# A hybrid conformer and Mamba-2 block in fp32 on 8 cores: feed-forward weights in units of 8 MB over four ring slots, two transfers of each under way

## The chip, the cores and the metric

The kernel runs on the 8 cores of one Trainium2 chip. The metric is the time on the device, in microseconds, of the slowest core. All data is float32, and each core reads all weights from its own copy in device memory (HBM).

## The reference

One layer over 256 positions of width 2048:

```
h   = rmsnorm(x);  P = h @ w_in        # split into conv a, conv gate, z, xBC, dt
u   = silu(layernorm(causal_conv31(a * sigmoid(gate))))
y   = gated_norm(ssd_chunked(silu(causal_conv4(xBC)), softplus(dt + bias)) + D x, z)
x   = x + rmsnorm(concat[u, y] @ w_out)
h   = rmsnorm(x)
f   = (silu(h @ w_gate) * (h @ w_up)) @ w_down      # w_gate, w_up: 2048 x 5632; w_down: 5632 x 2048
x   = x + rmsnorm(f)
```

The part that matters here is the feed-forward product with w_gate and w_up: 92 MB of weights of about 200 MB in all.

## The kernel before

Each core makes 32 of the 256 rows of the output. The first half (the "mix") also works on the rows before its own, up to 256 in all; the output product and the feed-forward work on the 32 own rows alone. So each weight is used for very few rows, and each core streams every weight once.

**The stream.** All weights come through one buffer, `ring`, of 128 partitions by 8 slots of 16 KB (16 MB in all). The list `stream` names the units in the order of their use: 20 units of 2 MB (`glu`, `c`, `block`, `z`; one slot each), 4 units of 4 MB for `w_out`, 24 feed-forward units, 10 units of 4 MB for `w_down`, three of 1 MB (`w_last`) and two of 512 KB (`w_end`). The feed-forward runs in three passes over columns, `PASSES`: 512, 512 and 384 columns of each of four column tiles (`TILES`), gate and up together. `PASS_K` says how many of the 16 blocks of 128 input channels lie in one unit: 2. Such a unit is 4 MB (rows of 32 KB in each partition), or 3 MB (24 KB) in the last pass, and takes two slots.

**Its transfers.** A unit of two slots is fetched by two transfers: even partitions and odd partitions, 64 rows each (the loop over `q`, lines 264 to 268). `part_loaded` has a semaphore for each slot. `must_be_free` gives the last earlier unit that has to be multiplied before a unit may overwrite its slots.

**The queue.** SyncE (SP) issues all of it in order, lines 313 to 321. Ahead of transfer t it waits until transfer t-3 has landed (`FLIGHT` is 3) and until the slots are free (`multiplied`, which TensorE raises after the last matmul of a unit); then it issues the DMA.

**TensorE.** `unit(n, q)` waits for all parts of unit n and returns half q of it. `row_product` (line 939) makes the products with w_out and w_down, line 1007 the feed-forward: for each block of 128 channels, gate and up, four column tiles of 32 output rows run side by side, each fp32 matmul as two instructions. After the first unit of a pass `hid_turn` (line 994) transposes the hidden rows of the pass before. Between w_out and the first feed-forward unit stands a chain over ScalarE, VectorE and TensorE: two norms and a transpose (`row_squares`, `row_root`, `join_sums`, lines 718 to 726). Weights go on arriving during it.

Of the kernel before, what the change touches and what calls it, by code (L numbers as in the profile page):

```python
# [24 lines left out]
P = 128  # L25
# [3 lines left out]
TILES = P // OWN  # L29
# [3 lines left out]
KC = D // P  # L33
# [14 lines left out]
RW = D // TILES  # L48
# [3 lines left out]
PASSES = [(at, min(BANK, FT - at)) for at in range(0, FT, BANK)]  # L52


WIDE, STEP = 8192, 4096
UNIT = -1
SLOTS = 8
SQ_ACT = 1088
FLIGHT = 3
# [14 lines left out]
             + [("c", n) for n in range(C_UNITS)] + [("block", BLOCK_UNITS - 2)] + [("z", n) for n in range(Z_UNITS)]  # L74
             + [("block", BLOCK_UNITS - 1)])
AT = {unit: n for n, unit in enumerate(MIX_ORDER)}
PASS_K = [min(KC, WIDE // (2 * TILES * w)) for _, w in PASSES]

DOWN_ORDER = [j * (FT // P) + (at + b) // P for at, w in PASSES for b in range(0, w, P) for j in range(TILES)]

# [16 lines left out]
def build(nc, x_win, x_own, params, post, w_dt, w_glu, w_c, w_blocks, w_z, w_out, w_ffn, w_down, w_last, w_end, out):  # L97
    ctx = ExitStack()
    with ctx:
# [18 lines left out]
        ring = keep("ring", [P, SLOTS * STEP])  # L118
# [5 lines left out]
        post_rows, _ = sb("post_rows", [TILES, 2, RW], e)  # L124
        seg_rhs, e = sb("seg_rhs", [P, WH, HEADS, OWN], e)
        gate_buf, _ = sb("gate_buf", [P, NB * BANK], e)
        sq_work, e = sb("sq_work", [P, RW], e)
        glu_row, _ = sb("glu_row", [P, NB * BANK], e)
# [6 lines left out]
        c_prod, _ = sb("c_prod", [P, GROUPS, OWN, TAPS4], rows_at)  # L135
        assert e <= place["at"]
        hid_t, e = sb("hid_t", [P, FF // P, OWN], rows_at)
# [33 lines left out]
        turn_by, _ = sb("turn_by", [P, WH, P], turn_at)  # L171
# [75 lines left out]
        stream = [({"glu": w_glu, "c": w_c, "block": w_blocks, "z": w_z}[kind][n], STEP) for kind, n in MIX_ORDER]  # L247
        AT_OUT = len(stream)
        stream += [(w_out[n], WIDE) for n in range(OUT_UNITS)]
        AT_FFN = []  # L250
        for w, (_, width), k in zip(w_ffn, PASSES, PASS_K):
            AT_FFN.append(len(stream))
# [7 lines left out]
        unit_slots, transfers, lap = [], [], [0] * SLOTS  # L260
        turn = 0
        for n, (src, size) in enumerate(stream):
            wide = size > STEP
            turn += turn % 2 if wide else 0
            parts = []
            for q in range(2 if wide else 1):
                slot = (turn + q) % SLOTS
                lap[slot] += 1
                parts.append((slot, 16 * lap[slot]))
                transfers.append((n, slice(q, P, 2) if wide else slice(0, P), *parts[-1]))  # L270
            unit_slots.append((turn, parts))
            turn += len(parts)

        def must_be_free(n):

            turn, parts = unit_slots[n]
            return max([m for m in range(n) if unit_slots[m][0] < turn + len(parts) - SLOTS], default=-1)

        SEG_BANKS = HEADS * OWN // BANK
        ACT_TURNS = (1, 4, 6)  # L280
# [3 lines left out]
        OUT_BANK, DOWN_BANKS, HT_BANK = 0, (0, 1), 2  # L284
# [23 lines left out]
        @block.sync  # L308
        def _(sp):
            for h in range(WH):  # L310
                sp.dma_start(x_rows[:, h, :], x_win[h * P:(h + 1) * P, :]).then_inc(x_loaded[h], 16)  # L311
            sp.dma_start(dt_cols[:, :, :], w_dt).then_inc(dtw_loaded, 16)  # L312
            for t, (n, rows, slot, landed) in enumerate(transfers):
                src, size = stream[n]
                at = unit_slots[n][0] % SLOTS * STEP
                if t >= FLIGHT:
                    _, _, earlier_slot, earlier_landed = transfers[t - FLIGHT]
                    sp.wait_ge(part_loaded[earlier_slot], earlier_landed)
                if must_be_free(n) >= 0:
                    sp.wait_ge(multiplied, must_be_free(n) + 1)  # L320
                sp.dma_start(ring[rows, at:at + size], src[rows, :]).then_inc(part_loaded[slot], 16)  # L321
            sp.wait_ge(out_made, 1)
            sp.dma_start(out, h_row[:, :]).then_inc(stored, 16)
            sp.wait_ge(stored, 16)
# [423 lines left out]

        @block.tensor
        def _(pe):  # L750
            def unit(n, q=0):

                turn, parts = unit_slots[n]
                if q == 0:
                    for slot, landed in parts:
                        pe.wait_ge(part_loaded[slot], landed)
                at, size = turn % SLOTS * STEP, stream[n][1]
                if size <= STEP:
                    return ring[:, at:at + size]
                return ring[:, at + q * size // 2:at + (q + 1) * size // 2]  # L760

            def tile(bank, j):
                return ps[j * OWN:(j + 1) * OWN, bank, :]
# [3 lines left out]
            for q in range(2 * KC // 4):  # L767
                h, k0 = q // (KC // 4), 4 * (q % (KC // 4))
                pe.wait_ge(turn_made, h + 1)
                for i in range(4):  # L770
                    last = pe.matmul(ps[:, q, i * P:(i + 1) * P], x_rows[:, h, (k0 + i) * P:(k0 + i + 1) * P], turn_by[:, h, :],  # L771
                                     start=True, stop=True)
# [6 lines left out]
            for k in range(KC // TILES):  # L779
                for j in range(TILES):  # L780
                    last = pe.matmul(tile(DT_BANKS[0], j)[:, 0:WIN], dt_w[:, TILES * k + j, :], x_t[:, TILES * k + j, :],
                                     start=(k == 0), stop=(k == KC // TILES - 1))
            last.then_inc(dt_multiplied, 1)
            for j in range(TILES):
                last = pe.matmul(tile(OWN_BANK, j), delta[:, :], x_rows[:, WH - 1, j * RW:(j + 1) * RW], start=True, stop=True)
# [147 lines left out]
            def row_product(w, chunks, banks, width, first, final):  # L933

                w = w.rearrange("p (k j b c) -> p k j b c", k=len(chunks), j=TILES, b=len(banks))
                for i, chunk in enumerate(chunks):
                    for b, bank in enumerate(banks):
                        for j in range(TILES):
                            last = pe.matmul(tile(bank, j)[:, 0:width], chunk, w[:, i, j, b, :], start=(first and i == 0),  # L939
                                             stop=(final and i == len(chunks) - 1))  # L940
                return last
# [13 lines left out]
            for n in range(2 * OUT_UNITS):  # L955
                if n == 1:
                    xs_turn(XS_UNITS - 1)
                    pe.wait_ge(post_loaded, 16)
                    pe.wait_ge(of_tile_made, 2)
                    for i in range(2):  # L960
                        last = pe.matmul(ps[:, POST_BANK + i, :], of_tile[:, :, :].rearrange("p j t -> p (j t)"),
                                         post_rows[:, i, :], start=True, stop=True)
                    last.then_inc(post_spread, 1)
                if n == 2:
                    scan()
                if n == OUT_UNITS:
                    pe.wait_ge(y_normed, GPT)
                    for b in range(GPT * GW // P):
                        last = pe.transpose(ps[:, YT_BANK, b * P:(b + 1) * P], y[:, b * P:(b + 1) * P], ident[:, :])
                    last.then_inc(y_turned, 1)  # L970
                    pe.wait_ge(y_ready, 1)
                last = row_product(unit(AT_OUT + n // 2, n % 2),
                                   [u[:, k, :] if k < CB else y_t[:, k - CB, :] for k in range(pair * n, pair * (n + 1))],
                                   [OUT_BANK], RW, n == 0, n == 2 * OUT_UNITS - 1)
                if n % 2:
                    last.then_inc(multiplied, 1)
# [5 lines left out]
            for b in range(RW // P):  # L982
                last = pe.transpose(ps[:, HT_BANK, b * P:(b + 1) * P], h_row[:, b * P:(b + 1) * P], ident[:, :])
# [13 lines left out]

            for i, ((_, width), ku) in enumerate(zip(PASSES, PASS_K)):
                if i >= 2:
                    pe.wait_ge(hid_made, i - 1)  # L1000
                for n in range(KC // ku):
                    for q in range(ku):
                        w = unit(AT_FFN[i] + n, q).rearrange("p (g j c) -> p g j c", g=2, j=TILES)
                        k = ku * n + q
                        for g in range(2):
                            for j in range(TILES):
                                last = pe.matmul(tile(pass_banks(i)[g], j)[:, 0:width], h_t[:, k, :], w[:, g, j, :],  # L1007
                                                 start=(k == 0), stop=(k == KC - 1))
                            if k == KC - 1 and g == 0:
                                last.then_inc(gate_done, 1)  # L1010
                    last.then_inc(multiplied, 1)
                    if i and n == 0:
                        hid_turn(i - 1)
# [6 lines left out]
            for n, q, k, chunks in steps:  # L1020
                if k == pair:
                    hid_turn(len(PASSES) - 1)
                if k == late_chunks // pair * pair:
                    pe.wait_ge(hid_ready, len(PASSES))
                last = row_product(unit(n, q), [hid_t[:, c, :] for c in DOWN_ORDER[k:k + chunks]], DOWN_BANKS, RW // 2, k == 0, False)
                if q or chunks == 1:
                    last.then_inc(multiplied, 1)
            for half in range(2):
# [85 lines left out]
```

## Time and profile before

| | us |
|---|---|
| median of the 2 runs shown (lowest to highest) | 607.71 (599.46 to 615.96) |
| the profiled execution: device time | 598.6 |
| its span on the slowest core, core 0 | 596.9 |
| spans of the 8 cores | 593.4 to 596.9 |

In the profiled execution core 0 moved 200.22 MB, at a mean of 335 GB/s. TensorE was busy for 363.0 us (61% of the span), VectorE for 65.4, ScalarE for 53.6. The busy share of the 16 DMA engines and the rate are given for 40 slices of 14.9 us each. Busy shares are averages over stages; what a stage is bound by is read from the waits in that stage.

### The profile page before, as it was taken

What the parts mean: (1) busy time and instruction counts of PE and PEld (TensorE: products, weight loads), DVE (VectorE), ACT (ScalarE), POOL (GpSimd) and SP (SyncE); (2) the same over time, 40 slices, a digit from 0 to 9 for tenths busy, and PEclk for the clock granted to TensorE, in tenths of its full rate; (3) what the DMA queues carried; (4) which work ended last, traced back from release to release, by engine and by line L of the source; (5) the groups of instructions that cost most, each with busy time, mean ns of one, the idle gap of its engine ahead of it and who ended that gap; (6) DMA issues with size and microseconds to landing.
All of it is one profiled execution on the core that took longest, in us unless ns stands there. A gap on an engine that the chain in (4) does not pass through costs nothing.

```text
span 596.9 us, 5697 instructions; the slowest of 8 cores (593.4 to 596.9 us)
## 1 busy us (share of the span) xinstructions
PE 363.0 (61%) x2553; PEld 182.4 (31%) x2553; DVE 65.4 (11%) x124; ACT 53.6 (9%) x108; POOL 6.2 (1%) x26
## 2 busy tenths in 40 slices
PE   2999999999956634453355434556455434553356
PEld 2867568487621101110011101112111112222123
DVE  2241010377300100000000000000000000000001
ACT  3242010221420200000000000000000100000000
POOL 3000000000000000000000000000000000000000
PEclk9999999999986777777767776776766776777768
DMA  8999999999999999999999999999999999999994
GB/s 248 324 332 335 339 342 343 341 338 357 337 346 354 336 345 350 348 347 324 358 336 347 344 347 349 329 338 345 336 346 349 339 347 346 349 339 344 347 326 173
DMA packets 10431, 200.22 MB, mean 335 GB/s; under 512 B 1700, under 2 KB 1956, under 8 KB 2344
## 3 DMA queue, kind: packets, MB, share of 16 engines
q1 hardware_dynamic: 10256, 199.63, 97.8%
q8 instruction: 20, 0.33, 0.2%
q10 hardware_dynamic: 152, 0.24, 0.2%
q14 instruction: 3, 0.02, 0.0%
HBM read 199.60 MB, written 0.26 MB: 335 GB/s over the span
## 4 chain that ended last, share of the span: by engine, by line
DMA 98%; SPq 0%; PE 0%; issue 0%; DVE 0%; ACT 0%; DVEq 0%
DMA ring<-in_w_ffn 45%; DMA ring<-in_w_down 21%; DMA ring<-in_w_glu 13%; DMA ring<-in_w_out 6%; DMA ring<-in_w_blocks 3%; DMA ring<-in_w_z 3%; DMA ring<-in_w_c 3%; DMA ring<-in_w_last 2%; DMA ring<-in_w_end 1%; SPq L321 0%; SPq L311 0%; DVE h_row L747 0%; PE ps L939 0%; ACT sq_work L487 0%; SPq L312 0%
## 5 line engine op out<-in xcount | busy, mean ns | idle before, releaser
L1007 PE MATMUL ps<-ring,h_t 128*32 128x512 f32 (+1 forms) x768 | 128.9, 837 | 132.4 <-DMA ring<-in_w_ffn 131.6
L1007 PEld LDWEIGHTS ps<-ring,h_t 128*32 128x32 f32 x768 | 35.0, 155 | 224.8 <-issue 223.6
L939 PE MATMUL ps<-ring,hid_t 128*32 128x256 f32 x704 | 60.7, 516 | 67.3 <-DMA ring<-in_w_down 66.0
L829 PE MATMUL ps<-x_t,ring 128*128 128x256 f32 x384 | 84.6, 380 | 0.0
L829 PEld LDWEIGHTS ps<-x_t,ring 128*128 128x128 f32 x384 | 72.6, 190 | 12.6 <-issue 2.9
L939 PEld LDWEIGHTS ps<-ring,hid_t 128*32 128x32 f32 x704 | 31.0, 147 | 96.9 <-issue 89.6
L736 DVE TENSOR_TENSOR hidden<-ps,silu_gate 128x512 f32<-128x512 f32 (+1 forms) x3 | 1.9, 647 | 260.5 <-PE ps L1007 260.5
L807 PE MATMUL ps<-ring,x_t 128*64 128x512 f32 x128 | 28.3, 595 | 0.0
L515 ACT ACTIVATE silu_gate<-ps 128x512 f32<-128x512 f32 (+1 forms) x3 | 1.7, 562 | 238.1 <-PE ps L1007 238.1
L939 PE MATMUL ps<-ring,y_t 128*32 128x512 f32 x64 | 11.3, 872 | 12.8 <-DMA ring<-in_w_out 12.8
L619 DVE SCALAR_TENSOR_TENSOR xs_t<-x_pad,par,xs_t 128x256 f32<-128x256 f32 x24 | 11.6, 485 | 45.8 <-ACT x_pad L418 45.2
L771 PE MATMUL ps<-turn_by,x_rows 128*128 128x128 f32 x64 | 9.5, 323 | 11.1 <-DVE turn_by L539 11.1
L743 DVE TENSOR_TENSOR scaled<-ps,post_g 128x256 f32<-128x256 f32 x2 | 0.8, 425 | 127.9 <-ACT sq_work L487 127.9
L807 PEld LDWEIGHTS ps<-ring,x_t 128*64 128x64 f32 x128 | 8.8, 137 | 17.3 <-issue 17.3
L487 ACT ACTIVATE sq_work<-ps 128x256 f32<-128x256 f32 (+1 forms) x3 | 1.4, 455 | 140.8 <-PE ps L939 140.8
L771 PEld LDWEIGHTS ps<-turn_by,x_rows 128*128 128x128 f32 x64 | 9.4, 238 | 11.1 <-issue 11.1
L592 DVE TENSOR_TENSOR taps_prod<-u_near,par 128x992 f32<-128x992 f32 x8 | 9.5, 1190 | 3.5 <-ACT u_near L444 3.3
L596 DVE TENSOR_REDUCE u<-taps_prod 128x32 f32<-128x992 f32 x8 | 9.5, 1186 | 0.3
L939 PEld LDWEIGHTS ps<-ring,y_t 128*32 128x32 f32 x64 | 2.8, 151 | 20.7 <-issue 20.7
L416 ACT ACTIVATE xs_t<-ps,par 128x256 f32<-128x256 f32 x8 | 4.5, 564 | 44.8 <-PE ps L829 44.8
L883 PE MATMUL ps<-ring,x_t 128*32 128x256 f32 x128 | 7.5, 381 | 0.0
L939 PE MATMUL ps<-ring,u 128*32 128x512 f32 x64 | 7.5, 595 | 0.0
(157 smaller groups left out, 140.5 us busy)
## 6 DMA issues: line engine op xcount, KB each, us to landing
ring<-in_w_ffn SPq DMA_DIRECT2D x32, 2048.0 KB, 18.3
ring<-in_w_down SPq DMA_DIRECT2D x20, 2048.0 KB, 18.2
ring<-in_w_ffn SPq DMA_DIRECT2D x16, 1536.0 KB, 13.6
ring<-in_w_glu SPq DMA_DIRECT2D x8, 2048.0 KB, 19.3
ring<-in_w_out SPq DMA_DIRECT2D x8, 2048.0 KB, 19.0
ring<-in_w_blocks SPq DMA_DIRECT2D x6, 2048.0 KB, 19.1
ring<-in_w_z SPq DMA_DIRECT2D x4, 2048.0 KB, 18.6
ring<-in_w_c SPq DMA_DIRECT2D x2, 2048.0 KB, 18.5
```

The source lines that it names most:

```text
L416: act.activation(dst, src, ACT.Identity, bias=pcol("xb", i), scale=pcol("xw", i * TAPS4 + TAPS4 - 1)).then_inc(x_first, 1)
L515: act.activation(silu_gate[:, i % 2, 0:width], ps[:, pass_banks(i)[0], 0:width], ACT.Silu).then_inc(gate_silu, 1)
L592: dve.tensor_tensor(taps_prod[:, :, :], windows(u_near[:, b, at:at + 1], [1, OWN], [1, TAPS]), pcol("dw_w", b * TAPS, TAPS).unsqueeze(1).t ...
L596: dve.tensor_reduce(u[:, b, :], taps_prod[:, :, :], AXIS_X, ALU.add).then_inc(conv_done, 1)
L619: dve.scalar_tensor_tensor(dst, x_pad[:, m % 2, k:k + WIN], pcol("xw", i * TAPS4 + k), dst, ALU.mult, ALU.add).then_inc(x_tap, 1)
L736: dve.tensor_tensor(hidden[:, i % 2, 0:width], ps[:, pass_banks(i)[1], 0:width], silu_gate[:, i % 2, 0:width], ALU.mult).then_inc(hid_made, 1)
L771: last = pe.matmul(ps[:, q, i * P:(i + 1) * P], x_rows[:, h, (k0 + i) * P:(k0 + i + 1) * P], turn_by[:, h, :], start=True, stop=True)
L807: last = pe.matmul(near_tile(NB * g + b, j), x_t[:, k, WIN - NEAR:WIN], w[:, i, g, b, j, :], start=(k == 0), stop=(k == KC - 1))
L829: last = pe.matmul(ps[:, block_bank(m), 0:WIN], w[:, b, k, :], x_t[:, k, :], start=(k == 0), stop=(k == KC - 1))
L883: last = pe.matmul(tile(Z_BANK, j)[:, 0:GPT * GW], x_t[:, k, WIN - OWN:WIN], w[:, i, j * GPT * GW:(j + 1) * GPT * GW], start=(k == 0), sto ...
L939: last = pe.matmul(tile(bank, j)[:, 0:width], chunk, w[:, i, j, b, :], start=(first and i == 0), stop=(final and i == len(chunks) - 1))
L1007: last = pe.matmul(tile(pass_banks(i)[g], j)[:, 0:width], h_t[:, k, :], w[:, g, j, :], start=(k == 0), stop=(k == KC - 1))
```

## The change

A feed-forward unit now holds 4 blocks of 128 channels in each pass: 8 MB with rows of 64 KB, or 6 MB with rows of 48 KB in the last pass. It takes four slots, half of the ring, and there are 12 such units in place of 24. Each is still fetched by two transfers of 64 rows, now of 4 MB (3 MB), that use the semaphores of the first two of the four slots. Where a transfer or the one before it belongs to such a unit, SyncE waits for transfer t-2 in place of t-3, so that two are under way. The slots of a unit come free, and the `multiplied` semaphore is raised, once for 4 blocks. The bytes, the matmuls and their order stay, as do all other units. On the host the arrays of w_gate and w_up are laid out by the same lines with the new `PASS_K`.

```diff
-PASS_K = [min(KC, WIDE // (2 * TILES * w)) for _, w in PASSES]
+PASS_K = [4 for _ in PASSES]
...
-            wide = size > STEP
-            turn += turn % 2 if wide else 0
+            taken = 4 if size > WIDE else 2 if size > STEP else 1
+            turn += -turn % taken
             parts = []
-            for q in range(2 if wide else 1):
+            for q in range(2 if taken > 1 else 1):
                 slot = (turn + q) % SLOTS
                 lap[slot] += 1
                 parts.append((slot, 16 * lap[slot]))
-                transfers.append((n, slice(q, P, 2) if wide else slice(0, P), *parts[-1]))
-            unit_slots.append((turn, parts))
-            turn += len(parts)
+                transfers.append((n, slice(q, P, 2) if taken > 1 else slice(0, P), *parts[-1]))
+            unit_slots.append((turn, taken, parts))
+            turn += taken
 
         def must_be_free(n):
 
-            turn, parts = unit_slots[n]
-            return max([m for m in range(n) if unit_slots[m][0] < turn + len(parts) - SLOTS], default=-1)
+            turn, taken, _ = unit_slots[n]
+            return max([m for m in range(n) if unit_slots[m][0] < turn + taken - SLOTS], default=-1)
+
+        def must_have_landed(t):
+
+            by_two = stream[transfers[t][0]][1] > WIDE or stream[transfers[t - 1][0]][1] > WIDE
+            return t - (FLIGHT - 1 if by_two else FLIGHT)
...
-                    _, _, earlier_slot, earlier_landed = transfers[t - FLIGHT]
+                    _, _, earlier_slot, earlier_landed = transfers[must_have_landed(t)]
...
-                if size <= STEP:
-                    return ring[:, at:at + size]
-                return ring[:, at + q * size // 2:at + (q + 1) * size // 2]
+                return ring[:, at + q * size // of:at + (q + 1) * size // of]
...
-                        w = unit(AT_FFN[i] + n, q).rearrange("p (g j c) -> p g j c", g=2, j=TILES)
+                        w = unit(AT_FFN[i] + n, q, ku).rearrange("p (g j c) -> p g j c", g=2, j=TILES)
```

## Rows read from the trace of the kernel before

**Rows 1.** The page: engines, slices (DMA share, GB/s), packets, shares of the chain.

```profile
PE 363.0 (61%) x2553; PEld 182.4 (31%) x2553; DVE 65.4 (11%) x124; ACT 53.6 (9%) x108; POOL 6.2 (1%) x26
...
DMA  8999999999999999999999999999999999999994
GB/s 248 324 332 335 339 342 343 341 338 357 337 346 354 336 345 350 348 347 324 358 336 347 344 347 349 329 338 345 336 346 349 339 347 346 349 339 344 347 326 173
...
q1 hardware_dynamic: 10256, 199.63, 97.8%
...
DMA 98%; SPq 0%; PE 0%; issue 0%; DVE 0%; ACT 0%; DVEq 0%
```

**Rows 2.** The chain in order of time: start us, us, what; its first and last transfers.

```profile
3.38 23.19 DMA ring<-in_w_glu
...
586.27 4.95 DMA ring<-in_w_end
```

**Rows 3.** Waits of SP, whole span: total us, times, longest us.

```profile
SPq L321 <- DMA ring<-in_w_ffn: 242.3, 48, 7.0
...
SPq L320 <- PE ps L829: 1.9, 1, 1.9
SPq L320 <- PE ps L883: 1.6, 1, 1.6
```

**Rows 4.** DMA issues: count, KB each, median us from issue to landing.

```profile
ring<-in_w_ffn SPq DMA_DIRECT2D x32, 2048.0 KB, 18.3
...
ring<-in_w_ffn SPq DMA_DIRECT2D x16, 1536.0 KB, 13.6
...
out_rows<-h_row SPq DMA_DIRECT2D x1, 256.0 KB, 2.2
```

**Rows 5.** Stretches of core 0: window, us, busy us of engines, clock, DMA share, GB/s.

```profile
23.00:83.00 60.00, 60.00 (x282) 42.55 (x274) 13.53 (x38) 13.43 (x25) 0.49 (x2) 1.00 1.00 341
...
178.00:379.00 201.00, 98.04 (x556) 25.61 (x551) 3.64 (x7) 4.41 (x9) 0.00 (x0) 0.72 1.00 344
395.00:449.00 54.00, 29.22 (x196) 9.31 (x188) 0.00 (x0) 0.60 (x1) 0.00 (x0) 0.72 0.99 341
465.00:574.00 109.00, 50.72 (x579) 26.32 (x579) 0.00 (x0) 1.98 (x3) 0.00 (x0) 0.72 1.00 345
```

**Rows 6.** The last pass on cores 1 and 4, the ends among the eight.

```profile
395.00:449.00 54.00, 28.66 (x195) 9.32 (x191) 0.00 (x0) 0.60 (x1) 0.00 (x0) 0.69 1.00 338
...
395.00:449.00 54.00, 28.32 (x192) 9.50 (x188) 0.00 (x0) 0.60 (x1) 0.00 (x0) 0.69 1.00 346
```

**Rows 7.** SP around the first feed-forward transfers: start us, us, issue.

```profile
177.70 0.47 SPq L321 DMA_DIRECT2D ring<-in_w_ffn  x1
183.72 0.47 SPq L321 DMA_DIRECT2D ring<-in_w_ffn  x1
189.75 0.47 SPq L321 DMA_DIRECT2D ring<-in_w_ffn  x1
```

**Rows 8.** TensorE from w_out to the feed-forward: start us, us, matmuls, idle before.

```profile
166.94 3.62 PE L939 MATMUL ps<-ring,u 128*32 128x512 f32 x32
...
189.87 5.23 PE L939 MATMUL ps<-ring,y_t 128*32 128x512 f32 x32 [5.92 <-DMA ring<-in_w_out]
...
201.77 6.09 PE L1007 MATMUL ps<-ring,h_t 128*32 128x512 f32 x32 [0.78 <-DVE h_t L726]
```

**Rows 9.** TensorE, units of the first two passes.

```profile
213.96 5.12 PE L1007 MATMUL ps<-ring,h_t 128*32 128x512 f32 x32 [6.09 <-DMA ring<-in_w_ffn]
...
373.65 5.49 PE L1007 MATMUL ps<-ring,h_t 128*32 128x512 f32 x32 [5.75 <-DMA ring<-in_w_ffn]
385.48 6.40 PE L1007 MATMUL ps<-ring,h_t 128*32 128x512 f32 x32 [6.34 <-DMA ring<-in_w_ffn]
```

**Rows 10.** TensorE, last two units of the last pass and start of w_down.

```profile
449.46 4.28 PE L1007 MATMUL ps<-ring,h_t 128*32 128x384 f32 x32 [3.86 <-DMA ring<-in_w_ffn]
458.65 4.80 PE L1007 MATMUL ps<-ring,h_t 128*32 128x384 f32 x32 [4.91 <-DMA ring<-in_w_ffn]
470.25 3.27 PE L939 MATMUL ps<-ring,hid_t 128*32 128x256 f32 x32 [6.79 <-DMA ring<-in_w_down]
473.44 0.55 PE L994 MATMUL ps<-ident,hidden 128*128 128x128 f32 x3
```

**Rows 11.** TensorE's waits between 178 and 379 us.

```profile
PE ps L1007 <- DMA ring<-in_w_ffn: 92.2, 14, 7.8
```

More of the change, by code:

```diff
@@ L750, in _, with unit @@
         def _(pe):
-            def unit(n, q=0):
-                turn, parts = unit_slots[n]
+            def unit(n, q=0, of=1):
+                turn, _, parts = unit_slots[n]
                 if q == 0:
@@ L971, in _ @@
                     pe.wait_ge(y_ready, 1)
-                last = row_product(unit(AT_OUT + n // 2, n % 2),
+                last = row_product(unit(AT_OUT + n // 2, n % 2, 2),
                                    [u[:, k, :] if k < CB else y_t[:, k - CB, :] for k in range(pair * n, pair * (n + 1))],
@@ L1024, in _ @@
                     pe.wait_ge(hid_ready, len(PASSES))
-                last = row_product(unit(n, q), [hid_t[:, c, :] for c in DOWN_ORDER[k:k + chunks]], DOWN_BANKS, RW // 2, k == 0, False)
+                last = row_product(unit(n, q, 2 if stream[n][1] > STEP else 1), [hid_t[:, c, :] for c in DOWN_ORDER[k:k + chunks]], DOWN_BANKS, RW // 2, k == 0, False)
                 if q or chunks == 1:
```

## The prediction

> **What bounds the kernel now.** I read the page first. TensorE is busy for 61% of the span, yet 98% of the chain that ended last is DMA, and from the second slice to the one before the last the DMA engines show a 9 [rows 1]. The reader is to see that the chain names almost nothing but the stream of weights from 3.38 us until the last landing at 586.27 + 4.95 = 591.22 us; 5.7 us of the span of 596.9 us lie behind it [rows 2]. Then the waits: in the first two passes TensorE waits 92.2 us for weights [rows 11], and SP, which issues the transfers, waits 48 times for a feed-forward transfer, 242.3 us in total, but only twice in the whole span for TensorE to free a slot, 3.5 us together, both in the mix [rows 3]. So ring space never limits the feed-forward: the rule "t-3 has landed" does. Last, is the queue ever empty? With three transfers of 2 MB under way each takes 18.3 us from issue to landing, so one lands every 18.3 / 3 = 6.1 us [rows 4]; the DMA share is 1.00 in the first two passes and 0.99 in the last [rows 5]. There is no gap to close. The only lever left is the rate while the engines are busy, 344 GB/s.
>
> **How much is touched.** 32 transfers of 2,097,152 bytes and 16 of 1,572,864 [rows 4] are 92.3 MB, at 344 GB/s 268 us. In the new form a transfer of 4 MB takes 12.2 us, one of 3 MB 2 x 13.6 / 3 = 9.1 us.
>
> **Issues.** 24 DMA issues of 0.47 us go away [rows 7]. SP spends the time between two issues waiting, so they are worth nothing: 0 us. (48 `unit` waits on TensorE become 24; TensorE idles for 92 us there: 0 us.)
>
> **Depth of the queue.** When a transfer lands, what is still queued must keep 16 engines busy until SP has issued the next. Before, two of 2 MB are left, 12.2 us. After, one of 4 MB is left, again 12.2 us; in the last pass 9.1 us in both. What has to be covered is an issue of 0.47 us and a start-up that is under the 2.2 us that the whole store of 256 KB takes [rows 4]. Cost 0 us. The thinnest place is the seam. The first feed-forward transfer now waits for the seventh of w_out rather than the sixth: it is issued at about 183.7 rather than 177.70 us [rows 7], when only the eighth, 2 MB or 6.1 us, is queued. 6.1 is over 2.7: 0 us. If that cover failed it would cost at most the 2.7 us once.
>
> **Slots.** A unit now needs half of the ring free, so unit n waits until n-2 is multiplied, and TensorE can only start once 8 MB are in. Step by step:
> - First unit: its half of the ring held w_out units 0 and 1; the second is multiplied at 166.94 + 3.62 = 170.6 us [rows 8], before 183.7. The second unit's half is free at 189.87 + 5.23 = 195.1 us [rows 8], and its first transfer is due when the first unit's first one lands, 189.8 + 12.2 = 202 us. No wait.
> - TensorE starts the first unit at 214 us, where the second unit starts now [rows 9], rather than at 201.77 [rows 8], about 12 us later. It is 12 us of lag behind the stream, and it is made up, since an 8 MB unit costs two of the old ones, 2 x (5.12 to 6.40) = 10.2 to 12.8 us [rows 8, 9], against 24.4 us for its arrival. The norm chain (done at 201.8) is hidden better than before.
> - Refill: the next transfer is due when the first half of the unit being loaded lands, 12.2 us after TensorE got its unit. TensorE frees it after 10.2 to 12.8 us, so SP issues at most 0.6 us late, with 12.2 us of queue beneath: 0 us.
> - Second to third pass, the tightest: TensorE gets its last 8 MB at 385.5 [rows 9] and needs up to 12.8 us, to 398.3; the first 3 MB transfer lands 9.1 us after 385.5, at 394.6. SP is 3.7 us late, with 9.1 us of queue: 5.4 us remain, over the 2.7. 0 us.
> - Into w_down: the last unit (6 MB) is in at 458.6 us as before and costs 4.28 + 4.80 = 9.1 us [rows 10]: done at 467.7 rather than 463.5. w_down's first unit is in at 470.25, and the turn of the last hidden rows stands at 473.44 [rows 10]; TensorE idles 6.79 us there now, which covers the 4.2. The slots of this unit are wanted by the third w_down unit, due at 470.2: no wait. From there on the stream is the one of before, the end included.
>
> So every wait that the change adds on SP falls under bytes that are already queued, and **structure gives 0 us**.
>
> **Rate of long rows.** This is the one unknown. Rows of one partition go from 32 to 64 KB (24 to 48 in the last pass). The trace has four sizes: 16 KB in the mix, 341 GB/s; 24 KB, 341; 32 KB in the first passes, 344, and in w_down, 345 [rows 5]. Doubling 16 to 32 KB goes with 0.9%; another would be 2.4 us of the 268. But the cores differ by as much, 338 to 346 in the same pass [rows 6]. I take 0, as the nearest row (32 against 24 KB) gives no more than that spread. Bounds, from the slices that lie in the feed-forward (the 13th to 30th) [rows 1]: at the fastest, 358 GB/s throughout, 268 x 14/358 = 10.5 us gained; at the slowest, 324, 268 x 20/324 = 16.5 us lost.
>
> The Trainium skill ("HBM Reference", Specifications) puts a core's share of its memory, with both cores of a pair streaming, at about 358 GB/s. By it the stage could gain those 10.5 us and no more. That the trace stands at 344 agrees with a stream at its memory's limit, not at its descriptors'.
>
> **Sum:** 598.6 (the profiled execution: span 596.9 and 1.7 around it) + 0 + 0 + 0 = 598.6, rounded to 599. Of the two runs shown, 599.46 is 0.1% above that execution and 615.96 is not; their median of 607.71 lies between, so I forecast for executions like the profiled one.
>
> **Rivals.**
> - *Longer rows stream faster.* For it: the 0.9% between 16 and 32 KB, and stretches at 350 and more. Against it: the packets already number one to a row (10256 of 199.63 MB [rows 1]) and the engines are busy throughout, so per-row overhead is small. At 350 GB/s over the stage: 268 x 6/350 = 4.6 us, 594; at the very most 588, which is still within 2%.
> - *Wider strides stream slower.* Consecutive rows of a transfer lie 64 KB apart in memory before (every second partition of 32 KB rows) and 128 KB after, and 16 engines read them side by side. If such streams meet in the same parts of the memory, the loss is at this stage, in the rate with the DMA share still at 1.00. Price at the slowest slice's rate: 615. It decides a verdict once the stage falls under 344 x 268/280 = 329 GB/s. Against it: 16 KB apart (mix) gives 341, 48 KB apart (last pass, not a power of two) 341, 64 KB apart 344 and 345 [rows 5]: a stride four times as wide lost nothing. The Trainium skill ("DMA: Bandwidth & Descriptors", Latency and other measured facts) states that copies slow down at large power-of-two row pitches: 207 GB/s at 512 KiB and 164 at 2 MiB, against a full 214. By its first figure the stage would lose 3.3%, an estimate of 9 us; the pitch here stays below it.
> - *The refill comes too late.* If some engines run so far ahead that one queued transfer doesn't hold them, each of 12 refills loses up to 2.2 us: 26 us, 625. Against: landings come at 6.02 and 6.03 us intervals [rows 7], so engines end a transfer close together.
> - *The change doesn't do what it says:* a row of 64 KB is cut into two packets of 32 KB, and the memory sees what it saw. 599 again.
>
> **Chances.** Forecast (599, own range 596 to 602) 0.60; faster rows 0.20, of which 0.04 beyond anything the slices show; wider strides 0.08; late refill 0.04; rows cut 0.08. Over 2% (12 us, about what a measurement of this kernel can tell from no change) faster: 0.04; slower: 0.08 + 0.04 = 0.12, less 0.02 for the mild half of the strides, 0.10; the same: 0.86. The range goes from 592 (the faster rival's 594 and some of its bound) to 611 (the mild strides, estimated from a rate of 329); what lies outside is some 0.12.
>
> **What would show it.** Right: about 8,720 packets on the queue (3,072 rows become 1,536); time to landing near 24.4 and 18.2 us for the two sizes; DMA share 1.00 in the feed-forward at 341 to 347 GB/s; TensorE's first feed-forward matmul at 214 us, in bursts of 10 to 13 us; SP with about a dozen short waits for TensorE. Wrong: a share under 0.97 there (refill), a share of 1.00 at under 335 GB/s (strides) or over 350 (rows), a landing of the last feed-forward transfer away from 458.6 us by more than 3, or w_down's first unit waiting for anything but its DMA.

## The result and the profile after

The changed kernel takes **602.23 us** (median of 11 runs, 600.81 to 619.78) against 598.73 us (10 runs, 597.29 to 615.96) on the same chip: a ratio of 1.0059 with a 95% interval of 1.0045 to 1.0073, so 0.6% or 3.5 us slower. The ratio leaves out slow executions, here the single times of 615.96 and 619.78 us. A second measurement further down gave 1.0067. I had forecast 599 us and no change. The time is 3.2 us above that, just outside the 596 to 602 that I had given the forecast itself, and a small change of the sign that I had thought less likely is clear of the noise.

The page after: slices, packets and chain. The rows are to be read beside [rows 1].

```profile
span 598.6 us, 5637 instructions; the slowest of 8 cores (595.9 to 598.6 us)
...
DMA  8999999999999999999999999999999999999994
GB/s 241 325 343 340 340 340 347 340 343 351 343 340 342 324 351 328 350 343 337 333 346 343 355 337 343 333 342 349 348 343 337 340 342 345 342 351 340 342 328 171
...
q1 hardware_dynamic: 8336, 199.63, 97.5%
...
DMA 97%; PE 2%; SPq 0%; issue 0%; DVE 0%; ACT 0%; DVEq 0%
```

The kernel is as bound by its stream as before. 1,920 packets are gone: 1,536 rows, and 24 transfers by 16 small ones that each transfer ends with (here I had forgotten 384). Next, TensorE and SP of core 0 around the first two units, from the timeline (start us, us, instruction):

```profile
212.73 0.47 SPq L326 DMA_DIRECT2D ring<-in_w_ffn  x1
...
224.74 0.47 SPq L326 DMA_DIRECT2D ring<-in_w_ffn  x1
...
237.29 0.47 SPq L326 DMA_DIRECT2D ring<-in_w_ffn  x1
```

```profile
212.85 8.54 PE L1010 MATMUL ps<-ring,h_t 128*32 128x512 f32 x64 [13.53 <-DMA ring<-in_w_ffn]
237.41 10.78 PE L1010 MATMUL ps<-ring,h_t 128*32 128x512 f32 x64 [16.02 <-DMA ring<-in_w_ffn]
```

The first unit is in at 212.7 (forecast 214), and TensorE is through with it at 212.85 + 8.54 = 221.4. SP wants its slots at 224.7, when the first half of the next unit lands: 3.3 us later. So no slot is late here. The waits of SP seem to say otherwise:

```profile
SPq L326 <- DMA ring<-in_w_ffn: 149.3, 22, 12.6
...
SPq L325 <- PE ps L1010: 103.6, 12, 10.6
```

This is a trap of the view. Ahead of such a transfer SP waits for two things, a landing and a free slot, and the whole idle time is put under one name. Compared one by one (time of each issue minus the landing that it waited for), all issues of the first two passes follow their landing at once on all eight cores; only around the last pass are a few late, by at most 1.6 us, with 9 us of queue beneath. The issues and durations of the transfers, to be read beside [rows 4], show a full queue too (the first line is of the 3 MB transfers, the second of the 4 MB ones):

```profile
ring<-in_w_ffn SPq DMA_DIRECT2D x8, 3072.0 KB, 18.2
...
ring<-in_w_ffn SPq DMA_DIRECT2D x16, 24.6
```

24.6 us for two transfers of 4 MB under way is one in 12.3 us; I had said 12.2. The loss hides in that one per cent: with all engines at work, the stream is a little slower. Core 0 from 190 to 385 us, before and then after (window, us, busy us by engine, clock, DMA share, GB/s):

```profile
190.00:385.00 195.00, 92.10 (x524) 24.14 (x522) 3.64 (x7) 4.41 (x9) 0.00 (x0) 0.74 1.00 343
...
190.00:385.00 195.00, 78.44 (x488) 22.09 (x484) 3.64 (x7) 4.41 (x9) 0.00 (x0) 0.62 0.99 340
```

On all eight cores this stretch runs at 342 to 345 GB/s before and 338 to 341 after, 2.3 us on its 67 MB. The last pass shows no such difference in these two executions (388 to 449 us: 339 to 345 before, 342 to 347 after).

### The profile page after: what moved, and what is told of

It is laid out like the page before. It is cut to its first block, busy times and chain, and to the rows that moved or that the text cites. A ratio compares the mean times of both kernels' runs of the same rounds, so it can differ in the third digit from the quotient of the medians.

```text
span 598.6 us, 5637 instructions; the slowest of 8 cores (595.9 to 598.6 us)
## 1 busy us (share of the span) xinstructions
PE 354.3 (59%) x2553; PEld 182.7 (31%) x2553; DVE 65.5 (11%) x124; ACT 53.6 (9%) x108; POOL 6.2 (1%) x26
## 4 chain that ended last, share of the span: by engine, by line
DMA 97%; PE 2%; SPq 0%; issue 0%; DVE 0%; ACT 0%; DVEq 0%
DMA ring<-in_w_ffn 42%; DMA ring<-in_w_down 21%; DMA ring<-in_w_blocks 12%; DMA ring<-in_w_out 9%; DMA ring<-in_w_z 6%; DMA ring<-in_w_c 3%; DMA ring<-in_w_last 2%; PE ps L1010 1%; DMA ring<-in_w_end 1%; SPq L316 0%; DVE h_row L752 0%; PE ps L942 0%; ACT sq_work L492 0%; SPq L317 0%; PE ps L951 0%
## 5 line engine op out<-in xcount | busy, mean ns | idle before, releaser
L1010 PE MATMUL ps<-ring,h_t 128*32 128x512 f32 (+1 forms) x768 | 113.6, 763 | 151.6 <-DMA ring<-in_w_ffn 151.6
L1010 PEld LDWEIGHTS ps<-ring,h_t 128*32 128x32 f32 x768 | 32.9, 142 | 230.6 <-issue 230.6
L942 PE MATMUL ps<-ring,hid_t 128*32 128x256 f32 x704 | 65.0, 547 | 62.1 <-DMA ring<-in_w_down 60.9
L942 PEld LDWEIGHTS ps<-ring,hid_t 128*32 128x32 f32 x704 | 32.6, 154 | 94.2 <-issue 87.3
```

## The experiments

Kernels of one batch ran on one chip and are compared with the kernel before on it; the batches differ (its median was between 598.7 and 607.1 us), so only ratios are compared across them. "Under way" counts transfers in the feed-forward. The last column gives the ratio and its 95% interval.

| kernel | unit | one transfer: partitions x bytes of each | under way | ratio |
|---|---|---|---|---|
| the change | 8 MB | 64 x 64 KB = 4 MB | 2 | 1.0059 (1.0045 to 1.0073) |
| after_again | 8 MB | the same | 2 | 1.0067 (1.0045 to 1.0089) |
| e1 | 8 MB | 64 x 64 KB = 4 MB | 2 or 3 | 1.0049 (1.0037 to 1.0062) |
| e13 | 8 MB | 64 x 2 pieces of 32 KB = 4 MB | 2 | 1.0053 (1.0034 to 1.0071) |
| e3 | 4 MB | 128 x 32 KB = 4 MB | 2 | 1.0046 (1.0031 to 1.0062) |
| e8 | 4 MB | 128 x 32 KB = 4 MB | 3 | 1.0046 (1.0020 to 1.0072) |
| e2 | 8 MB | 64 x 32 KB pieces = 2 MB | 3 | 1.0015 (1.0003 to 1.0027) |
| e10 | 8 MB | 32 x 64 KB = 2 MB | 3 | 1.0033 (1.0016 to 1.0051) |
| e11 | 4 MB | 128 x 16 KB pieces = 2 MB | 3 | 1.0036 (1.0022 to 1.0051) |
| e7 | 4 MB | 64 x 32 KB = 2 MB | 4 | 0.9992 (0.9981 to 1.0003) |
| e9 | 4 MB | 32 x 32 KB = 1 MB | 6 | 1.0000 (0.9980 to 1.0020) |
| e4 | 4 MB | 64 x 32 KB = 2 MB | 2 | 1.0123 (1.0108 to 1.0138) |
| e12 | 8 MB | 16 x 64 KB = 1 MB | 6 | 1.2929 (1.2898 to 1.2961) |
| e14 | 4 MB | 64 x 32 KB, partitions 0-63, then 64-127 | 3 | 1.2841 (1.2804 to 1.2877) |
| e15 | 8 MB | 64 x 64 KB, the same halves | 2 | 1.2958 (1.2925 to 1.2991) |

**Batch 1: the row, the depth or the unit.** After the result I had three theories: a 64 KB row is served more slowly; two transfers are too few; the unit of half a ring does harm. e1 gives the change its third transfer back:

```diff
-            return t - (FLIGHT - 1 if by_two else FLIGHT)
+            return t - FLIGHT
```

> The change as it is, but every transfer waits for t-3 again: up to three of the 4 MB transfers are under way, as far as the slots are free. Theory of the row (a packet of 64 KB in one row is served more slowly than two of 32 KB): the loss stays, 1.005 to 1.007 of the kernel before. Theory of the depth (two transfers are too few for 16 engines that end 3 to 7 us apart): the loss goes, 0.998 to 1.002. Theory of the unit (half of the ring for one unit, slots freed late, rows of one transfer 128 KB apart): the loss stays, 1.005 to 1.007.

Measured 1.0049: the loss stays. The slots let the third transfer go for only part of the time, though: three were under way for 63% of the first two passes and two for the rest. e8 below has three throughout and settles the depth. e2 keeps the unit and cuts the transfers to the old size:

```diff
-            for q in range(2 if taken > 1 else 1):
+            for q in range(taken):
...
-                transfers.append((n, slice(q, P, 2) if taken > 1 else slice(0, P), *parts[-1]))
+                piece = slice(q // 2 * size // (taken // 2), (q // 2 + 1) * size // (taken // 2)) if taken > 1 else slice(0, size)
+                transfers.append((n, slice(q % 2, P, 2) if taken > 1 else slice(0, P), *parts[-1], piece))
...
-                sp.dma_start(ring[rows, at:at + size], src[rows, :]).then_inc(part_loaded[slot], 16)
+                sp.dma_start(ring[rows, at + piece.start:at + piece.stop], src[rows, piece]).then_inc(part_loaded[slot], 16)
```

> The units of 8 MB over four slots stay, but each row of 64 KB (48 KB in the last pass) is fetched in two pieces by separate transfers, so that transfers are 2 MB with pieces of 32 KB, one semaphore for each slot and three under way, as before the change. TensorE still waits for the whole unit. Theory of the row: the loss goes, 0.998 to 1.002. Theory of the depth: the loss goes too, 0.998 to 1.002. Theory of the unit: it stays, 1.005 to 1.007.

Measured 1.0015. The unit, with its late start of TensorE and its coarse freeing of slots, costs about a quarter of the loss (up to half of it by the interval); the rest goes with the transfers. e3 does the reverse, from the kernel before: units and rows as they were, transfers of 4 MB.

```diff
-            for q in range(2 if wide else 1):
+            whole = AT_FFN[0] <= n < AT_DOWN
+            for q in range(2 if wide and not whole else 1):
...
-                    _, _, earlier_slot, earlier_landed = transfers[t - FLIGHT]
+                    in_ffn = AT_FFN[0] <= n < AT_DOWN or AT_FFN[0] <= transfers[t - 1][0] < AT_DOWN
+                    _, _, earlier_slot, earlier_landed = transfers[t - (FLIGHT - 1 if in_ffn else FLIGHT)]
```

> The kernel before, its units of 4 MB and rows of 32 KB, but each feed-forward unit comes in one transfer of all 128 partitions (4 MB) and two are under way, as in the change. Theory of the row: no loss, 0.998 to 1.002. Theory of the depth: the loss of the change, 1.004 to 1.007. Theory of the unit: no loss, 0.998 to 1.002.

Measured 1.0046 with rows of 32 KB: most of the loss comes without the rows and without the unit of the change. The rates of these three say the same. From 200 to 380 us, with a DMA share of 1.00 on every core, the eight cores of e2 ran at 342 to 344 GB/s, those of e1 at 340 to 342 and those of e3 at 338 to 341. e4 has the last two lines of this diff alone.

> The kernel before with only two of its 2 MB transfers under way in the feed-forward, so that one of 2 MB (6.1 us) is queued when one lands. Theory of the row: no loss while that still covers the spread of 3 to 7 us between the first and the last engine, 0.999 to 1.004. Theory of the depth: a loss larger than that of the change, since half as much is queued, 1.008 to 1.03. Theory of the unit: as that of the row.

Measured 1.0123. Here depth counts: one transfer of 2 MB, 6.1 us, queued at a landing isn't enough, though it is far over the 2.7 us that I had worked out. How it costs time is open. Engines that run dry are the obvious guess, but the DMA share stays at 0.99 to 1.00 and it is the rate that is lower (338 to 341 GB/s from 200 to 380 us, 332 to 337 from 395 to 455). What I had not looked at is how far apart the engines are. The 16 arrivals of one transfer, which the trace records one by one, lie 6.5 us apart on average in the first two passes of the kernel before (4.2 us after); in e4 they are pressed into 2.3 us. The difference of two landings, on which I had rested, says nothing on this.

**Batch 2: the kernel before again, where it is lost, and more depth.** before_again is the kernel before, unchanged.

> The kernel before against itself, for the width of the comparison and for its trace on the chip of these runs: 0.999 to 1.001 by every theory.

Measured 1.0004 (0.9990 to 1.0018). e5 and e6 make the change in some passes alone:

```diff
-PASS_K = [4 for _ in PASSES]
+PASS_K = [4, 4, 2]
```

> The change in the first two passes alone (8 units of 8 MB); the last pass keeps its 3 MB units, in transfers of 1.5 MB, three under way. Theory of the grain (a stream in transfers of 4 MB is slower than one of 2 MB, in proportion to its bytes): 67 of the 92 MB, so 1.003 to 1.005. Theory of the hand-over (the few late issues, 1.6 us at most, which the trace shows only around the last pass, do the harm): nothing, 0.999 to 1.001.

Measured 1.0038 (1.0023 to 1.0053).

```diff
-PASS_K = [4 for _ in PASSES]
+PASS_K = [2, 2, 4]
```

> The change in the last pass alone (4 units of 6 MB, transfers of 3 MB, two under way); the first two passes are as before. Theory of the grain: 25 of the 92 MB in transfers of 3 MB, so 1.001 to 1.002. Theory of the hand-over: the whole loss, 1.004 to 1.006.

Measured 1.0019 (1.0003 to 1.0036). The two add up to the loss of the change (0.38 + 0.19 = 0.57 of 0.59%), and, as far as the intervals tell, roughly as their bytes. So it isn't a loss of the seams, where the few late issues are. Where it is can be read in one stretch inside the first two passes, on cores 0 and 1 of kernels that ran on the same chip (window, us, busy us by engine, clock, DMA share, GB/s). before_again:

```profile
200.00:380.00 180.00, 86.42 (x477) 22.24 (x481) 2.03 (x4) 2.74 (x4) 0.00 (x0) 0.70 1.00 341
200.00:380.00 180.00, 85.73 (x474) 22.43 (x478) 2.03 (x4) 2.83 (x5) 0.00 (x0) 0.71 1.00 340
```

e5_long_512:

```profile
200.00:380.00 180.00, 66.35 (x455) 18.41 (x453) 1.39 (x2) 1.33 (x3) 0.00 (x0) 0.67 1.00 334
200.00:380.00 180.00, 66.39 (x456) 18.86 (x456) 1.94 (x4) 2.37 (x3) 0.00 (x0) 0.67 1.00 334
```

On all eight cores it is 340 to 342 against 333 to 338 GB/s, with a DMA share of 0.99 to 1.00 in both. The engines aren't idle, they are slower: that column can't show this loss, the last one does. 67 MB at 335 in place of 341 is 3.5 us, against the 2.3 us that the ratio gives. e7 raises the depth of the kernel before to four:

```diff
-                    _, _, earlier_slot, earlier_landed = transfers[t - FLIGHT]
+                    in_ffn = AT_FFN[0] <= n < AT_DOWN or AT_FFN[0] <= transfers[t - 1][0] < AT_DOWN
+                    _, _, earlier_slot, earlier_landed = transfers[t - (FLIGHT + 1 if in_ffn and t > FLIGHT else FLIGHT)]
```

> The kernel before with four 2 MB transfers under way in the feed-forward in place of three. Two of them cost 1.2% (1.0123). Theory of the depth (what is queued when one lands limits the stream): a gain, 0.994 to 0.999. Theory of the grain: three already keep every engine supplied and only the size of a transfer counts, so 0.999 to 1.001.

Measured 0.9992: three of 2 MB are enough.

**Batch 3: the size of a transfer.** The theory was now that the bytes of one transfer (its grain) decide. before_third is the kernel before again; e8 is e3 without its second change, so with t-3 throughout. e9 halves the grain of the kernel before, with as many semaphores as a unit has transfers and six under way:

```diff
-            for q in range(2 if wide else 1):
-                slot = (turn + q) % SLOTS
+            fine = AT_FFN[0] <= n < AT_DOWN
+            for q in range(4 if fine else 2 if wide else 1):
+                slot = (turn + q // 2) % SLOTS + SLOTS * (q % 2) if fine else (turn + q) % SLOTS
...
+                transfers.append((n, slice(q, P, 4) if fine else slice(q, P, 2) if wide else slice(0, P), *parts[-1]))
```

e10 cuts the 8 MB unit into four transfers of whole 64 KB rows:

```diff
-                transfers.append((n, slice(q, P, 2) if taken > 1 else slice(0, P), *parts[-1]))
+                transfers.append((n, slice(q, P, taken), *parts[-1]))
...
-            return t - (FLIGHT - 1 if by_two else FLIGHT)
+            return t - FLIGHT
```

> The kernel before once more, for its trace on the chip of these runs: 0.998 to 1.002 by every theory.

> The kernel before with each feed-forward unit (rows of 32 KB) in one transfer of 4 MB, and three under way in place of two, so that after a landing 8 MB are queued. Theory of the grain: the size of one transfer alone costs, so 1.003 to 1.006 as with two (1.0046). Theory of the depth (with the grain of 4 MB two are too few): back to 0.999 to 1.002.

> The kernel before with each feed-forward unit in four transfers of 32 rows (1 MB, 0.75 MB in the last pass) and six under way: the same bytes queued as before, half the grain. Theory of the grain: a gain of the size of half the loss from 2 to 4 MB, 0.996 to 0.999. Theory of the depth: the bytes queued after a landing rise from 4 to 5 MB, and four transfers of 2 MB gave 0.9992, so 0.998 to 1.001.

> The units of 8 MB with rows of 64 KB over four slots, but fetched by four transfers of 32 rows (2 MB, 1.5 MB in the last pass), three under way as before. Theory of the grain: the row costs nothing, as with pieces of 32 KB (1.0015), so 1.000 to 1.002. Theory of the row (64 KB packets, 128 KB or more apart, are served more slowly, and the 4 MB transfers of 32 KB rows lost for another reason): 1.004 to 1.007.

before_third gave 0.9994 (0.9975 to 1.0013). e8: 1.0046, so 4 MB loses at either depth. e9: 1.0000, the forecast gain of the grain theory isn't there; within 0.2% the curve is flat from 1 to 2 MB. e10: 1.0033 lies between the two theories and decides nothing. It is a kernel with 2 MB transfers that loses over half as much as the change. What it has beyond e2 (1.0015) are whole rows of 64 KB and transfers over every fourth partition; the two intervals overlap.

**Batch 4: size, row or number of partitions.** All 4 MB transfers so far had either 64 KB rows or 128 partitions. e13 has neither: the change, with each row of the buffer filled from two places in memory.

```diff
-            stream += [(w[n], k * 2 * TILES * width) for n in range(KC // k)]
+            stream += [(w[2 * n:2 * n + 2].rearrange("u p c -> p u c"), k * 2 * TILES * width) for n in range(KC // k)]
...
-                sp.dma_start(ring[rows, at:at + size], src[rows, :]).then_inc(part_loaded[slot], 16)
+                dst = ring[rows, at:at + size]
+                if size > WIDE:
+                    dst = dst.rearrange("p (u c) -> p u c", u=2)
+                sp.dma_start(dst, src[rows]).then_inc(part_loaded[slot], 16)
```

> The change as it is (units of 8 MB, transfers of 4 MB over 64 partitions, two under way), but each row of 64 KB comes from two places in memory, 4 MB apart, so that every packet is 32 KB (24 KB in the last pass). Theory of the grain: the loss of the change, 1.004 to 1.007. Theory of the row (packets of 64 KB): only what the unit costs, 1.000 to 1.002.

Measured 1.0053. Its packets show that the rows were cut, 1,536 more than in the change:

```profile
q1 hardware_dynamic: 9872, 199.63, 97.8%
```

So the loss doesn't need the long row. It doesn't need the wide stride either: the rows of one transfer lie 64 KB apart in memory here, as in the kernel before. e11 asks for the number of partitions:

```diff
-                transfers.append((n, slice(q, P, 2) if wide else slice(0, P), *parts[-1]))
+                halved = AT_FFN[0] <= n < AT_DOWN
+                piece = slice(q * size // 2, (q + 1) * size // 2) if halved else slice(0, size)
+                transfers.append((n, slice(q, P, 2) if wide and not halved else slice(0, P), *parts[-1], piece))
```

> The kernel before, but the two transfers of a feed-forward unit are the left and right halves of the rows of all 128 partitions (16 KB each, 2 MB; 12 KB in the last pass), not the even and odd partitions; three under way. Theory of the grain (bytes of one transfer): nothing, 0.998 to 1.002. Theory of the shape (a transfer over 128 partitions is slower than one over every second partition, which would also be the 1.0046 of the two kernels with 4 MB over 128 partitions): 1.003 to 1.006.

Measured 1.0036, which by the ratio alone would speak for the shape. The stretches of core 0 say where it is lost:

```profile
200.00:380.00 180.00, 87.47 (x485) 22.21 (x484) 1.38 (x2) 1.19 (x2) 0.00 (x0) 0.71 1.00 344
...
395.00:455.00 60.00, 30.20 (x208) 9.86 (x204) 0.00 (x0) 0.60 (x1) 0.00 (x0) 0.70 1.00 326
```

With 128 partitions in 2 MB the first two passes run at 342 to 344 GB/s on all cores, against 335 to 339 for the change (after_again) and 336 to 340 for e13 on the same chip. The loss of e11 lies in the last pass (324 to 332, against 340 to 343 in after_again), where its pieces are 12 KB. So the shape is acquitted for the first two passes, and the size of the transfer is what after_again, e13, e3 and e8 share.

after_again is the change, unchanged.

> The change once more, on the chip of these runs: 1.004 to 1.007 by every theory.

Measured 1.0067. e12 goes the other way with the 8 MB unit, to transfers of 16 rows:

```diff
+            fine = size > WIDE
+            for q in range(8 if fine else 2 if taken > 1 else 1):
+                slot = (turn + q // 2) % SLOTS + SLOTS * (q % 2) if fine else (turn + q) % SLOTS
...
+                transfers.append((n, slice(q, P, 8) if fine else slice(q, P, 2) if taken > 1 else slice(0, P), *parts[-1]))
```

> The units of 8 MB with rows of 64 KB, fetched by eight transfers of 16 rows (1 MB, 0.75 MB in the last pass), six under way. Theory of the grain: only what the unit costs, 1.000 to 1.002. Theory of the row: as the 2 MB transfers of such rows or more, 1.003 to 1.006.

Measured 1.2929: neither theory had this. The stretch of core 6, and the slices:

```profile
GB/s 278 334 339 347 341 341 347 341 345 233 201 208 209 211 211 208 209 204 204 201 212 208 208 211 204 213 204 211 200 211 209 212 243 326 332 336 324 344 330 188
```

```profile
200.00:380.00 180.00, 43.44 (x296) 12.35 (x288) 3.64 (x7) 3.81 (x8) 0.00 (x0) 0.60 1.00 208
```

The DMA share is 1.00 again, at 208 GB/s. It is the sharpest case of "busy isn't fast": a packet of 64 KB takes 5.1 us (median of 1,024) rather than 3.05 us in e10.

**Batch 5: which partitions.** The memory side of e12 is that of e10, but its transfers write every eighth partition. e14 (from the kernel before) and e15 (from the change) alter only which 64 partitions go together:

```diff
-                transfers.append((n, slice(q, P, 2) if wide else slice(0, P), *parts[-1]))
+                rows = slice(q * P // 2, (q + 1) * P // 2) if AT_FFN[0] <= n < AT_DOWN else slice(q, P, 2)
+                transfers.append((n, rows if wide else slice(0, P), *parts[-1]))
```

e15 has the same two lines, with `size > WIDE` as the condition.

> The kernel before, but the two transfers of a feed-forward unit write partitions 0 to 63 and 64 to 127 in place of the even and the odd ones: same sizes, rows and number under way, and memory is read in one contiguous run of 2 MB. Theory of the memory (how its rows are read decides): nothing or a gain, 0.996 to 1.002. Theory of the entries (the Trainium skill, SBUF: State Buffer, Door 1: partitions reach 16 ports, and 0 to 63 only eight of them) if engines stay in step: rate near the 209 GB/s of the kernel with every eighth partition, 1.2 to 1.3. Theory of the entries with slip (engines may run a whole transfer apart, so that some write one half while others write the other): 1.003 to 1.05.

> The change, but the two 4 MB transfers of a unit write partitions 0 to 63 and 64 to 127. Theory of the memory: as the change, 1.002 to 1.007. Theory of the entries, engines in step: 1.2 to 1.3. With slip: an engine stays on its entry for 256 KB and only two transfers are under way, so slipping by one transfer leaves engines without work: 1.05 to 1.3, clearly more than e14.

Measured 1.2841 and 1.2958. The transfers of e14, 2 MB each and three under way, and a stretch of core 3:

```profile
ring<-in_w_ffn SPq DMA_DIRECT2D x32, 2048.0 KB, 29.8
```

```profile
200.00:380.00 180.00, 53.56 (x298) 14.53 (x298) 2.90 (x6) 3.46 (x6) 0.00 (x0) 0.63 1.01 211
```

29.8 us rather than 18.3 [rows 4], with memory read in one contiguous run of 2 MB for each transfer. The units of the mix are read in such runs too, at 341 GB/s [rows 5], and e3 reads runs of 4 MB at 338 to 341; so it isn't how memory is read, it is the side that writes. The engines don't slip a transfer apart to share the halves; the theory with slip is out. The Trainium skill ("SBUF — State Buffer", Door 1: The DMA port swizzle) says that bits of the partition's number choose one of 16 ports, so that 0 to 63 reach eight. By that page's bits every eighth partition reaches eight too. Half of the 435 GB/s that it gives for all ports is 217, an estimate; the traces agree with 208 to 216 GB/s in e12 and e14 and 205 to 210 in e15.

## Why the prediction was right or wrong

- **What bounds the kernel:** right. The chain is DMA before and after.
- **Issues, slots, TensorE:** right in the main. TensorE starts at 212.85 (forecast 214), no slot is late by more than 1.6 us (3.7), and w_down's first unit waits for its DMA; the bursts are shorter than forecast, 7 to 11 us (10 to 13). That structure gives 0 us is off by little: e2, which keeps the unit, measured 0.15% (0.03 to 0.27%), some 0.9 us.
- **Depth of the queue:** right for the change (e8 beside e3: no gain by a third transfer), for a wrong reason, so in part by luck. "Engines end a transfer close together" was read from the time between landings; they are 6.5 us apart. e4 shows the price at half the depth, 1.2%, where my sum of 0.47 + 2.2 us against 6.1 would have said nothing. The seam, where I leaned on that sum, passed unharmed.
- **Rate of long rows, 0 us: the step that failed.** Of the 0.6%, 3.5 us, that the change lost, all but the 0.9 us of e2 is in this term: some 2.6 us where I had put nothing. The size was inside the bounds that I had written (10.5 gained, 16.5 lost), but I took 0 and let the trend of 16 to 32 KB point to a gain. And it was named after the wrong thing. I varied the row in my head, since the trace has three row lengths (I had counted four: w_down has the 32 KB of the first passes). Its transfers are of 2 MB, 1.5 MB in the last pass, and less at the end, so on larger ones it had no row at all, and I didn't bound them. e13 lost 0.53% with packets of 32 KB, and e3 and e8 0.46%: the loss goes with the 4 MB of a transfer. Whether a row of 64 KB adds a little of its own is not resolved (0.67% in after_again against 0.53% in e13, and 1.0033 in e10 against 1.0015 in e2, each within the intervals).
- **The rival "wider strides stream slower"** gave the sign and the form of the loss (lower GB/s at a share of 1.00), though not its size: it asked for under 335 GB/s, and the stretch ran at 338 to 341, or 335 to 339 in after_again. It isn't the cause: e13 loses with its rows 64 KB apart as before, e3 and e8 with their 32 KB rows side by side. The rival of faster rows is out, and so is that of cut rows, as 1,536 packets are gone.

What stays open is why a 4 MB transfer is slower than two of 2 MB. The runs exclude, as what the loss needs, the number under way, the length of a packet, the stride and, in the first two passes, the number of partitions. The size of a transfer is what the slower kernels share, but not all that costs: e10 loses 0.33% with 2 MB. And the profiled executions of e8 and e10 show no lower rate from 200 to 380 us (338 to 340 and 339 to 340 GB/s, against 339 to 341 in before_third) though their runs as a whole are slower, so the loss isn't there in each execution. A tempting guess is that the engines meet at the ports of e12, and that a longer transfer keeps a pair together for longer. It was not tested, and the trace doesn't name the engine of a packet.

## What to carry to other kernels

A DMA share of 1.00 says that engines have work, not that they are fast: read the GB/s of the same stretch on all cores. Once transfers of 1 or 2 MB keep the queue full there is nothing to win from larger ones, and the change lost 0.6%; but two of 2 MB under way are too few (1.2%). Choose with care which partitions a transfer writes: every second one ran at 340 to 345 GB/s, while one half and then the other cost 28%.

## What the runs showed of the hardware

- Transfers that write partitions 0 to 63 and then 64 to 127, or every eighth one, ran at 205 to 216 GB/s in place of 340, with all 16 DMA engines busy (e12, e14, e15).
- The 16 engines end one 2 MB transfer 6.5 us apart on average, longer than the 6.1 us between two landings (the kernel before, three under way); with two under way it is 2.3 us (e4), and the kernel 1.2% slower.
- From 2 to 4 MB for one transfer the mean rate of the cores fell from 341 to 335 GB/s (before_again and e5), and with pieces or rows of 32 KB it was 343 in 2 MB and 339 in 4 MB (e2 and e3); from 2 to 1 MB the time didn't change (e9).
- Pieces of 12 KB over 128 partitions ran at 324 to 332 GB/s, pieces of 16 KB at 342 to 344 (e11).
